# Stick-breaking attention with interleaved projections: where a projection tile stands between the logits pieces of a pair

## The chip, the cores and the metric

The kernel runs on all 8 cores of one Trainium2 chip. Each core works on 2 of the 16 sequences and the cores exchange nothing. The metric is the device time of the slowest core, in microseconds (us). A profile shows one execution on its slowest core; this one is core 5.

## What is computed

A layer norm over x, one wide projection `h = x @ w_in` cut into nine parts of 1024 columns, two parallel branches, a gated merge and a closing layer norm. The part that the change touches is the attention branch with the projections that run beside it:

```
logits = einsum('bqhd,bkhd->bhqk', q * scale, k)        # 128-query blocks, keys up to the block's end
log_not_beta = where(mask, log_sigmoid(-logits), 0)      # mask: strictly causal
later   = reverse cumsum of log_not_beta, exclusive
weights = where(mask, exp(log_sigmoid(logits) + later), 0)
out     = einsum('bhqk,bkhd->bqhd', weights, v)
...
u = c_val * sigmoid(c_gate);  u = causal_depthwise_conv(u)   # the convolution branch
```

16 heads of width 64, sequence length 2048, model width 1024. The kernel never forms the logarithms: it takes s = sigmoid(-logit), runs a cumulative product P over the keys, and the weight is the difference of two neighbours of P.

## The kernel before, in words

**Stages.** For each of the two sequences a core runs: input layer norm, the v projection, the attention stage, the output gates and merge, and the closing layer norm, with barriers between them. The attention stage is the long one: in the profiled execution it lies between about 222 and 1112 us for the first sequence and between about 1740 and 2635 us for the second.

**Chunks and pairs.** The heads are taken two at a time: chunk c (0 to 7) holds two heads, and for each of its 16 query blocks (pair 0 to 15 of the chunk) both heads are worked together. Time runs backwards in the data, so pair 0 has 16 key blocks (2048 keys) and pair 15 has one. A pair's logits come in pieces of up to 512 keys: pairs 0 to 3 have 4 pieces, pairs 4 to 7 have 3, pairs 8 to 11 have 2, pairs 12 to 15 have 1.

**A pair through the engines.**
- TensorE (PE) makes the logits of a piece for both heads (L691, two matmuls, `lg`), for the first piece with two mask matmuls more (L697). There are four logits banks, `lq`, that is two pieces of two heads. The matmul of a bank waits until ScalarE has read what was in it (`s_sig`), so the third piece of a pair waits for the sigmoids of its first piece, and the fourth for those of the second.
- ScalarE (ACT) takes the sigmoid of each piece and head into `PiX` (L837). There are 4 `PiX` buffers, two pairs' worth: the first sigmoid of a head waits until GpSimd has differenced the same head of two pairs earlier (`s_sub`).
- VectorE (DVE) scans each head's row once all of its pieces are there (L1009, a cumulative product).
- GpSimd (POOL) takes the difference of neighbours into `wb` in bf16 (L552).
- SyncE (SP) issues one transposing DMA for each head (L435, `wb` to `wT`).
- PE multiplies the transposed weights with v three pairs later (L713, into the one bank `pv`), and DVE gates the result (L1001), between its scans of the two heads of the pair that is then current. The matmuls of L713 wait for that gating of the pair before.

**The tiles between.** Beside each chunk runs other work, cut into tiles of 128 x 512 outputs: q, k and z of the next chunk, the two halves `ug` and `uv` of the convolution's input (all of them 8 matmuls, L599 when called from the attention loop into `po`), and the convolution `cv` (9 matmuls, L669). `turn_table` deals these tiles to heads by a share of the work; in each chunk pairs 0 to 12 have one to three tiles. The tiles use two banks in turn, `pj`, so a tile waits until the tile two earlier has been read: by ACT for q, k (L801), ug (L808) and cv (L816 and L819), by ACT and then DVE for z (L808, L964) and uv (L971).

**What sets the order.** `pair_steps` writes out the order of a pair: its logits pieces and its tiles. PE and ACT both walk this list in order. DVE takes the tiles that stand ahead of a pair's last logits piece (`EARLY`) before the scan of the pair's first head, and the tiles behind it (`LATE`) between the scans of its two heads, ahead of the gating. GpSimd's and SyncE's own lists are ordered by turn and not by this list. GpSimd's turn of a head holds the weight loads that have come due (L385), the spread of the convolution's weights (L517), the running sums over cv tiles (L527, L530) and the difference L552. SyncE's turn holds the write of a cv tile (L417), the write and four reads of the convolution's input (L421, L427) and the transposing DMA (L435).

Of the kernel before, what the change touches and what calls it, by code (L numbers as in the profile page):

```python
# [57 lines left out]
def pieces_of(n):  # L58
    return (item_len(n) + 511) // 512
# [34 lines left out]
def pair_steps(P):  # L94

    tiles = TURN[2 * P] + TURN[2 * P + 1]
    steps = []
    for p in range(pieces_of(2 * P)):
        if p >= 2 and tiles:
            steps.append(("tile", tiles[0]))  # L100
            tiles = tiles[1:]
        steps.append(("qk", p))
    return steps + [("tile", tile) for tile in tiles]


STEPS = [pair_steps(P_) for P_ in range(NP)]
EARLY, LATE = [], []
for steps_ in STEPS:
# [1040 lines left out]
```

## Time and profile before

| | us |
|---|---|
| median of two timed runs (3137.84 and 3235.41) | 3186.63 |
| the profiled execution, its own time | 3085.72 |
| its span, core 5 (the other cores: 3052.0 to 3078.9) | 3084.1 |
| PE busy | 2226.5 |
| DVE busy | 2054.6 |
| GpSimd busy | 1857.6 |
| ACT busy | 1219.7 |

Busy time is a sum over the whole span. In the attention stages no engine is busy throughout, so the chain of waits is read along with it. A row of a timeline gives the start, the duration, the engine, the line and operation, what is written from what, how many were merged into the row, and in brackets how long the engine had been idle before it and what released it.

### The profile page before, as it was taken

Reading aid. Unit: us, or ns where it says so; the run is one execution under the profiler, and the core shown is the slowest. Engines: PE = TensorE matmul, PEld = TensorE weight load, DVE = VectorE, ACT = ScalarE, POOL = GpSimd, SP = SyncE. Lnnn points to the kernel's source line nnn. Section 1 sums busy time; section 2 is a strip of 40 time slices with the busy share of each in tenths; the row PEclk is TensorE's granted clock in tenths of the full one; section 3 lists DMA queues with packets and bytes.
Section 4 is the critical chain, followed back from the end, with each engine's and each line's share of the span. In section 5 each row is a group of like instructions: output and inputs, shape, how many; then the busy total and the mean of one; then the engine's idle time right before and its main releaser. Section 6 shows DMA issues by size and latency. Waiting matters only on the chain.

```text
span 3084.1 us, 49036 instructions; the slowest of 8 cores (3052.0 to 3084.1 us)
## 1 busy us (share of the span) xinstructions
PE 2226.5 (72%) x14792; PEld 1047.1 (34%) x14792; DVE 2054.6 (67%) x1856; ACT 1219.7 (40%) x2217; POOL 1857.6 (60%) x1133
## 2 busy tenths in 40 slices
PE   4487777776787679896517877777777775898953
PEld 3463333333333234342106333333333322343421
DVE  4519878878887843525973388878878886444178
ACT  1324444444444334312342345444444443343132
POOL 1417778778777943343653368769768779233436
PEclk9998888888888789998757888888888876899986
DMA  3338669769758767643142487579669758776242
GB/s 91 59 32 121 106 108 136 111 102 135 119 98 126 126 170 140 120 38 124 77 167 29 52 129 126 96 115 140 106 104 137 110 108 131 171 143 93 25 150 96
DMA packets 827936, 336.82 MB, mean 109 GB/s; under 512 B 762628, under 2 KB 791300, under 8 KB 827686
## 3 DMA queue, kind: packets, MB, share of 16 engines
q1 hardware_dynamic: 640486, 283.34, 44.5%
q0 software_dynamic: 187200, 50.34, 17.2%
q8 instruction: 132, 2.16, 0.3%
q14 instruction: 118, 0.97, 0.1%
HBM read 182.59 MB, written 58.72 MB: 78 GB/s over the span
## 4 chain that ended last, share of the span: by engine, by line
PE 40%; issue 16%; DVE 16%; POOL 12%; DMA 9%; SPq 4%; ACT 2%; POOLq 1%; DVEq 1%; ACTq 0%
PE po L599 14%; PE lg L599 12%; DVE U L1009 7%; POOL U L552 7%; DMA U<-U 6%; PE po L669 3%; PE lg L641 3%; PE lg L691 3%; PE po L713 2%; SPq L435 2%; DMA U<-x 2%; ACT U L837 1%; SPq L427 1%; POOL ws L385 1%; POOL R L517 1%
## 5 line engine op out<-in xcount | busy, mean ns | idle before, releaser
L1009 DVE TENSOR_TENSOR_SCAN U<-U,po 128x1536 f32<-128x1536 f32 (+15 forms) x512 | 1224.9, 2417 | 261.1 <-ACT U L837 261.0
L552 POOL TENSOR_TENSOR U<-U 128x1536 bf16<-128x1536 f32 (+15 forms) x512 | 1018.0, 2001 | 408.8 <-DVE U L1009 328.9
L837 ACT ACTIVATE U<-lg 128x512 f32<-128x512 f32 (+3 forms) x1280 | 608.5, 542 | 753.6 <-POOL U L552 545.8
L599 PE MATMUL po<-hT,ws 128*128 128x512 bf16 x2976 | 780.4, 413 | 16.4 <-DVE R L971 12.9
L691 PE MATMUL lg<-U 64*128 64x512 bf16 (+3 forms) x1280 | 288.2, 389 | 236.1 <-ACT U L837 231.3
L599 PEld LDWEIGHTS po<-hT,ws 128*128 128x128 bf16 x2976 | 285.5, 104 | 409.8 <-issue 160.4
L713 PE MATMUL po<-U,R 128*64 128x128 bf16 x4352 | 204.3, 248 | 193.4 <-DMA U<-U 135.5
L599 PE MATMUL lg<-hT,ws 128*128 128x512 bf16 x1120 | 260.8, 388 | 32.1 <-SPq L369 17.5
L713 PEld LDWEIGHTS po<-U,R 128*64 128x64 bf16 x4352 | 160.1, 126 | 291.6 <-issue 290.2
L385 POOL DMA_DIRECT2D ws<-w_in x144 | 130.3, 908 | 188.3 <-PE lg L599 90.0
L691 PEld LDWEIGHTS lg<-U 64*128 64x128 bf16 x1280 | 72.4, 94 | 402.9 <-issue 372.6
L669 PE MATMUL po<-R 128*128 128x512 bf16 x576 | 176.0, 463 | 45.6 <-POOL R L517 19.2
L599 PEld LDWEIGHTS lg<-hT,ws 128*128 128x128 bf16 x1120 | 111.3, 100 | 172.4 <-issue 46.1
L971 DVE TENSOR_TENSOR R<-po,sg 128x512 bf16<-128x512 f32 x64 | 154.3, 2410 | 3.1 <-PE po L599 3.1
L758 PE MATMUL lg<-U 128*128 128x512 bf16 x352 | 94.8, 433 | 77.8 <-DVE R L1084 70.4
L628 PE MATMUL lg<-identb,U 128*128 128x128 bf16 x256 | 32.4, 306 | 162.9 <-POOL U L496 155.1
L496 POOL TENSOR_TENSOR U<-U 128x1024 bf16<-128x1024 f32 x32 | 78.3, 2453 | 116.2 <-DVE U L950 83.6
L517 POOL TENSOR_TENSOR R<-mask,wP 128x1152 bf16<-128x1152 bf16 x64 | 135.5, 2119 | 0.2
L590 POOL TENSOR_TENSOR R<-R,U 128x1024 f32<-128x1024 f32 x32 | 75.2, 2350 | 99.9 <-DVE R L1078 99.9
L1053 DVE TENSOR_TENSOR U<-lg,sg 128x512 f32<-128x512 f32 x44 | 30.4, 692 | 127.8 <-PE lg L599 68.8
L669 PEld LDWEIGHTS po<-R 128*128 128x128 bf16 x576 | 61.1, 113 | 144.7 <-issue 108.9
L594 POOL TENSOR_TENSOR R<-R,U 128x1024 f32<-128x1024 f32 x32 | 81.9, 2563 | 46.1 <-DVE R L1107 46.1
(123 smaller groups left out, 2628.8 us busy)
## 6 DMA issues: line engine op xcount, KB each, us to landing
ws<-w_in POOLq DMA_DIRECT2D x144, 256.0 KB, 8.2
U<-x SPq DMA_DIRECT2D x64, 512.0 KB, 4.2
conv_rows<-R SPq DMA_DIRECT2D x64, 256.0 KB, 3.0
U<-conv_rows SPq DMA_DIRECT2D x64, 256.0 KB, 6.0
y<-R SPq DMA_DIRECT2D x32, 512.0 KB, 2.6
U<-U SPq DMA_TRANSPOSE x512, 3.6
u_phases<-R SPq DMA_DIRECT2D x16, 512.0 KB, 6.9
R<-u_phases SPq DMA_DIRECT2D x64, 128.0 KB
```

Source lines behind the costliest of these rows:

```text
L385: e.dma_start(out=ws3[i % NWS], in_=w_spec(i).rearrange("(k p) n -> p k n", p=128)).then_inc(s_w[i % NWS], 16)
L517: e.tensor_tensor(out=Wc[g % NWC].rearrange("p (d b n) -> p d b n", d=ND, b=NPH), in0=free_ap(mask32[:, :], 0, [[0, ND], [0, NPH], [1, 32] ...
L552: e.tensor_tensor(out=wb[g % NWB][:, 0:L], in0=PiX[g % NPIX][:, 0:L], in1=PiX[g % NPIX][:, 1:L + 1], op=ALU.subtract).then_inc(s_sub, 1)
L599: ins = e.matmul(out=acc, lhsT=wt[:, kc, :], rhs=rhs3[:, kc, t4 * 512:(t4 + 1) * 512], start=(kc == 0), stop=(kc == NCH - 1))
L641: ins = e.matmul(out=acc[:, j4 * 128:(j4 + 1) * 128], lhsT=hT3[:, kc, tb_ * 128:(tb_ + 1) * 128], rhs=wt[:, kc, :], start=(kc == 0), stop= ...
L669: ins = e.matmul(out=acc, lhsT=Wc[g % NWC][:, d * 128:(d + 1) * 128], rhs=uP[c % 2][:, t4, d:d + NTAU], start=(d == 0), stop=(d == ND - 1))
L691: ins = e.matmul(out=lq[(nqk + h) % 4][:, 0:mm], lhsT=qT[cb][hs, col0:col0 + 128], rhs=kT[cb][hs, c0:c0 + mm], start=True, stop=(arg > 0))
L713: ins = e.matmul(out=pv[hs, 0:128], lhsT=vrev3[:, qb + j, c * 128 + h * 64: c * 128 + (h + 1) * 64], rhs=wT[(g + h) % NWT][:, j * 128:(j + ...
L758: ins = e.matmul(out=PP[(2 * tb + half) % 6], lhsT=mT3[:, kc, tb * 128:(tb + 1) * 128], rhs=wo[half][:, kc, :], start=(kc == 0), stop=(kc ...
L837: e.activation(out=PiX[g % NPIX][:, 1 + arg * 512: 1 + arg * 512 + m], in_=lq[nqk % 4][:, 0:m], func=AF.Sigmoid, scale=-0.125).then_inc(s_ ...
L971: e.tensor_tensor(out=free_ap(uW, t4 * 128, [[1, 128], [NTAU, NPH]]), in0=pacc.rearrange("p (t a) -> p t a", a=NPH), in1=sg[SGI[s, "ug", c ...
L1009: e.tensor_tensor_scan(out=PiX[ib][:, 1:L + 1], data0=PiX[ib][:, 1:L + 1], data1=zb, initial=1.0, op0=ALU.mult, op1=ALU.max).then_inc(s_sc ...
```

## The change

In `pair_steps` the test that lets a tile stand ahead of a logits piece becomes stricter by one piece. Before, a tile was put ahead of the third and ahead of the fourth piece of a pair; now only ahead of the fourth. What is not placed there follows the last piece, as it did before.

```diff
     for p in range(pieces_of(2 * P)):
-        if p >= 2 and tiles:
+        if p >= 3 and tiles:
             steps.append(("tile", tiles[0]))
             tiles = tiles[1:]
         steps.append(("qk", p))
```

Pairs 0 to 3 of a chunk keep one tile ahead of their fourth piece, where they had two tiles ahead of their last pieces; pairs 4 to 7 have none ahead of their third and last piece, where they had one. Pairs 8 to 15 are unchanged. The number of instructions, their shapes and the tiles' own order stay the same.

PE, pair 0 of chunk 3 in the first sequence, with the rows on either side: `lg` are logits pieces, `po2` and `po3` are tiles, L713 is the product with v. Before:

```order
L713 MATMUL po0<-U,R1 64x128 x8
L691 MATMUL lg0<-U 128x512 x2
L697 MATMUL lg0<-negmask,identb 128x128 x2
L691 MATMUL lg1<-U 128x512 x2
L599 MATMUL po2<-hT,ws3 128x512 x8
L691 MATMUL lg0<-U 128x512 x2
L669 MATMUL po3<-R2 128x512 x9
L691 MATMUL lg1<-U 128x512 x2
L599 MATMUL po2<-hT,ws3 128x512 x8
L713 MATMUL po0<-U,R1 64x128 x6
```

and now:

```order
L713 MATMUL po0<-U,R1 64x128 x8
L691 MATMUL lg0<-U 128x512 x2
L697 MATMUL lg0<-negmask,identb 128x128 x2
L691 MATMUL lg1<-U 128x512 x2
L691 MATMUL lg0<-U 128x512 x2
L599 MATMUL po2<-hT,ws3 128x512 x8
L691 MATMUL lg1<-U 128x512 x2
L669 MATMUL po3<-R2 128x512 x9
L599 MATMUL po2<-hT,ws3 128x512 x8
L713 MATMUL po0<-U,R1 64x128 x6
```

The third piece (the second `lg0`) follows the second at once, the q tile moves behind it, and the cv tile (L669) moves behind the last piece.

ACT, pair 2 of the same chunk (its last piece has 256 keys). Before:

```order
L837 ACTIVATE U<-lg0 128x512 x2
L837 ACTIVATE U<-lg1 128x512 x2
L801 ACTIVATE U<-po2 128x512
L837 ACTIVATE U<-lg0 128x512 x2
L816 ACTIVATE R2<-po3,cvec 128x512
L819 ACTIVATE R2<-po3,cvec 128x512
L837 ACTIVATE U<-lg1 128x256 x2
```

and now:

```order
L837 ACTIVATE U<-lg0 128x512 x2
L837 ACTIVATE U<-lg1 128x512 x2
L837 ACTIVATE U<-lg0 128x512 x2
L801 ACTIVATE U<-po2 128x512
L837 ACTIVATE U<-lg1 128x256 x2
L816 ACTIVATE R2<-po3,cvec 128x512
L819 ACTIVATE R2<-po3,cvec 128x512
```

The sigmoids of the third piece stand ahead of the q tile's copy, and those of the last piece ahead of the two readings of the cv tile.

DVE, pairs 3 and 4 of the chunk (scans of 1664 and 1536 keys; L971 is the uv tile, L1001 the gating). Before:

```order
L1009 SCALAR_TENSOR_TENSOR U<-U,po 128x1664
L971 TENSOR_TENSOR R<-po,sg 128x128x4
L1009 SCALAR_TENSOR_TENSOR U<-U,po 128x1536
L1001 TENSOR_TENSOR R<-po,U 128x128
L1009 SCALAR_TENSOR_TENSOR U<-U,po 128x1536
```

and now:

```order
L1009 SCALAR_TENSOR_TENSOR U<-U,po 128x1664
L1009 SCALAR_TENSOR_TENSOR U<-U,po 128x1536
L971 TENSOR_TENSOR R<-po,sg 128x128x4
L1001 TENSOR_TENSOR R<-po,U 128x128
L1009 SCALAR_TENSOR_TENSOR U<-U,po 128x1536
```

The uv tile's product moves from ahead of the scan of pair 4's first head to behind it. GpSimd's and SyncE's own orders are the same in both kernels.

## Rows read from the trace of the kernel before

**Rows 1.** The page's groups: busy us, mean ns of one, idle before, releaser.
```profile
L1009 DVE TENSOR_TENSOR_SCAN U<-U,po 128x1536 f32<-128x1536 f32 (+15 forms) x512 | 1224.9, 2417 | 261.1 <-ACT U L837 261.0
L552 POOL TENSOR_TENSOR U<-U 128x1536 bf16<-128x1536 f32 (+15 forms) x512 | 1018.0, 2001 | 408.8 <-DVE U L1009 328.9
...
L691 PE MATMUL lg<-U 64*128 64x512 bf16 (+3 forms) x1280 | 288.2, 389 | 236.1 <-ACT U L837 231.3
```

**Rows 2.** Timeline of DVE, chunk 3 of the first sequence and the next chunk's start.
```profile
556.51 4.42 DVE L1009 TENSOR_TENSOR_SCAN U<-U,po 128x2048 f32<-128x2048 f32 x1 [8.51 <-ACT U L837]
...
571.84 4.14 DVE L1009 TENSOR_TENSOR_SCAN U<-U,po 128x1920 f32<-128x1920 f32 x1
577.94 3.89 DVE L1009 TENSOR_TENSOR_SCAN U<-U,po 128x1792 f32<-128x1792 f32 x1 [1.96 <-ACT U L837]
...
604.73 3.09 DVE L1009 TENSOR_TENSOR_SCAN U<-U,po 128x1408 f32<-128x1408 f32 x1 [2.84 <-ACT U L837]
...
666.26 4.42 DVE L1009 TENSOR_TENSOR_SCAN U<-U,po 128x2048 f32<-128x2048 f32 x1 [8.04 <-ACT U L837]
```

**Rows 3.** Timeline of PE in the same chunk, pairs 0, 2, 3 and 5.
```profile
547.94 0.61 PE L691 MATMUL lg<-U 64*128 64x512 bf16 x2
548.48 3.59 PE L599 MATMUL po<-hT,ws 128*128 128x512 bf16 x8
...
552.33 2.12 PE L669 MATMUL po<-R 128*128 128x512 bf16 x9
...
571.63 0.58 PE L691 MATMUL lg<-U 64*128 64x512 bf16 x1 [4.55 <-ACT U L837]
572.17 3.92 PE L669 MATMUL po<-R 128*128 128x512 bf16 x9
...
577.98 0.65 PE L691 MATMUL lg<-U 64*128 64x512 bf16 x2 [0.96 <-ACT U L837]
578.56 1.90 PE L599 MATMUL po<-hT,ws 128*128 128x512 bf16 x8
...
602.26 0.48 PE L691 MATMUL lg<-U 64*128 64x384 bf16 x1 [4.39 <-ACT U L837]
...
606.20 1.14 PE L713 MATMUL po<-U,R 128*64 128x128 bf16 x28
```

**Rows 4.** Timeline of ACT in the same chunk, pairs 0 and 2.
```profile
548.00 2.07 ACT L837 ACTIVATE U<-lg 128x512 f32<-128x512 f32 x4 [2.08 <-PE lg L697]
...
555.24 0.68 ACT L819 ACTIVATE R<-po,cvec 128x512 f32<-128x512 f32 x1
555.81 1.09 ACT L837 ACTIVATE U<-lg 128x512 f32<-128x512 f32 x2
...
570.89 1.58 ACT L837 ACTIVATE U<-lg 128x512 f32<-128x512 f32 x3 [5.40 <-POOL U L552]
...
577.45 1.15 ACT L837 ACTIVATE U<-lg 128x256 f32<-128x256 f32 x3
```

**Rows 5.** Timeline of GpSimd in the same chunk, pairs 0 and 2.
```profile
561.14 3.60 POOL L552 TENSOR_TENSOR U<-U 128x2048 bf16<-128x2048 f32 x1 [11.71 <-DVE U L1009]
...
582.03 3.17 POOL L552 TENSOR_TENSOR U<-U 128x1792 bf16<-128x1792 f32 x1 [2.46 <-DVE U L1009]
```

**Rows 6.** The chain of waits in the same chunk, pair 4's transposing DMA.
```profile
611.84 10.72 DMA U<-U
```

**Rows 7.** Windows: busy PE, PEld, DVE, ACT, POOL; PEclk, DMA share, GB/s.
```profile
600.00:605.00 5.00, 2.74 (x7) 1.00 (x8) 2.16 (x2) 3.48 (x7) 4.99 (x4) 0.50 1.38 244
...
610.00:615.00 5.00, 5.00 (x49) 2.42 (x49) 4.81 (x5) 2.56 (x6) 4.98 (x5) 1.00 0.95 196
```

**Rows 8.** Timeline of DVE in chunks 0 and 7 of the first sequence.
```profile
227.99 8.73 DVE L1009 TENSOR_TENSOR_SCAN U<-U,po 128x2048 f32<-128x2048 f32 x2 [6.62 <-ACT U L837]
...
1060.98 2.82 DVE L1009 TENSOR_TENSOR_SCAN U<-U,po 128x1280 f32<-128x1280 f32 x1 [8.88 <-ACT U L837]
```

**Rows 9.** Timeline of PE in chunk 7, pair 6.
```profile
1055.13 4.00 PE L669 MATMUL po<-R 128*128 128x512 bf16 x9 [8.28 <-POOL R L517]
```

## The prediction

> **What bounds the kernel now.** I read the page's groups first, then the gaps of VectorE (DVE) over a chunk, then the same stretch on the other engines, and the chain of waits last. The reader should see in the groups that DVE's scans stand still for 261.1 us, always for ScalarE's (ACT's) sigmoids, GpSimd's differences for 328.9 us for those scans, and TensorE's (PE's) logits matmuls for 231.3 us, for sigmoids too [rows 1]. So nobody is busy throughout: the attention stage is a ring. A difference frees a buffer for a sigmoid, a pair's sigmoids let its scan start, the scan lets the next difference start.
>
> The ring is cut once in each of the 8 chunks of a sequence. In chunk 3 DVE starts its first long scan at 556.51 after 8.51 us of idleness; the first scan of chunk 4 follows 109.75 us later, at 666.26 [rows 2]. In between DVE waits for sigmoids ahead of pair 2 (1.96) and of pair 5 (2.84) [rows 2]. GpSimd waits 11.71 us at the chunk's start and 2.46 at pair 2 [rows 5]; around pair 5 it is busy for 4.99 of 5 us and 4.98 of 5 us [rows 7], so DVE's wait there delays nobody. Later the chain of waits goes through one transposing DMA of pair 4 that takes 10.72 us from 611.84 [rows 6], then over PE to the chunk's end. What counts is when the sigmoids of pair 0 and of pair 2 are complete, and whether the chain carries the gain on.
>
> **Pair 0, the chunk's start (saves 2.1 us).** Before: the second piece's logits end at 548.55, the q tile takes 3.59 from 548.48, the cv tile 2.12 from 552.33 [rows 3]. ACT reads the cv tile twice, the second time for 0.68 from 555.24; only then come the last piece's sigmoids at 555.81, 1.09 for two [rows 4], and the scan at 556.51 [rows 2]. Now the third piece follows the second at once. That adds a wait: its matmuls need the first piece's banks, and ACT's first four sigmoids run from 548.00 for 2.07 [rows 4], 0.52 each, so the second bank is free at 549.04, 0.5 after PE gets there. (The nearest row of such a wait is 0.96, at 577.98 [rows 3], and nothing is the other end.) The q tile queues behind it. Third piece 0.6 from 549.04, q tile 3.6: 553.2. ACT copies the tile (0.6) while the last piece is made, and takes one sigmoid (0.55): the scan starts near 554.4, against 556.51. The cv tile and its readings lie behind, beside a scan of 4.42.
>
> **Pair 2 (saves 1.4 us more).** Its sigmoids wait for a difference of pair 0 until 570.89 [rows 4]; PE has waited 4.55 us at the third piece, goes on at 571.63, does the cv tile from 572.17 in 3.92, then the last piece; ACT reads the cv tile and reaches the last piece at 577.45 [rows 3, 4], and the scan starts at 577.94 [rows 2], 7.05 after the release. The q tile had been done ahead of the wait. Now it comes behind it: release to the end of the third piece 1.28 as before, q tile 3.6 at the slow clock, its copy 0.6, the last piece's first sigmoid and the step to DVE 0.5: 5.95, a gain of 1.1. At the fast clock (1.90 for the tile, 578.56 [rows 3]) it would be 2.8, but DVE caps it: the scan before this one lasts from 571.84 for 4.14 [rows 2], so 1.96 can be won. From below it is nothing, were the moved tile to cost all that the cv tile did. I take 1.4, nearer to the slow case.
>
> **Pairs 3 to 7 (nothing).** Pair 5's scan comes earlier by about what ACT's cv readings take, 1.3, but GpSimd has work left over there [rows 7]. DVE's uv products in pairs 4 and 7 move from ahead of the first head's scan to behind it: same engine, same sum.
>
> **Does the chain carry it on?** At the DMA of 611.84 four things meet: the difference of pair 4, the reading of pair 5's cv tile (which SyncE writes out just ahead), the write of the convolution's input, and the product with v of pair 1, which frees the DMA's target. All must come 3.5 us earlier or have slack. The product ended at 606.20 + 1.14 = 607.34 [rows 3], 4.5 us ahead of the DMA [rows 6]. It will hardly come earlier: PE's wait at pair 5 ends at 602.26, now about 598.7, and behind it PE has the cv tile (3.9) that it used to do ahead of that wait, then the other tile (2.7, clock rising) and the product: about 606.5. The DMA wants to start at 608.3, so some 2 us of slack are left of 4.5. It fits, and I count 3.5 for a chunk. Chunk 4 starts out of nearly the same gap (8.04 [rows 2]), and I take the six chunks 1 to 6 as alike, since they hold the same list of tiles.
>
> **Chunk 0** starts at 227.99 [rows 8], with PE at the fast clock and no cv tile. The cut is a ug tile of 1.90, less the new wait and a sigmoid: 1.0, and half a microsecond in pair 2. I take 1.5 for the first sequence and 2.2, as in the other chunks' start, for the second.
>
> **Chunk 7** has a different hole: DVE waits 8.88 us ahead of pair 6, until 1060.98 [rows 8], because the third piece stands behind a cv tile (1055.13, 4.00) which itself waits 8.28 for its weights from GpSimd [rows 9], while GpSimd then waits for the scan. Now the third piece goes ahead of that tile and the first head's scan runs in the hole. The second head's scan still follows the gating, whose product with v stands behind the cv tile; it comes about 3.5 earlier, not 8.9, and GpSimd, with one difference (2.3) already done, up to 5.8. I take 4.7, between them.
>
> **The clock.** Eight tile matmuls took 3.59 in one place and 1.90 in another [rows 3]; the granted clock was 0.50 (1.2 GHz) from 600 to 605, after a wait of 4.39, and 1.00 (2.4 GHz) from 610 to 615 [rows 3, 7]. The change takes tiles out from ahead of waits, so PE idles longer there; the sums above use the slow times behind each wait. The Trainium skill, "TensorE: Matmul & The Clock Gate", section "Why this matters for your kernels", says that idle gaps between bursts of matmuls drop the clock and are to be avoided; that speaks against this change. By that rule the trace agrees that the clock falls, but the gaps were long enough for it already. Rival 3 is what it comes to if the longer gaps do cost.
>
> **Sum.** Six chunks of 3.5 are 21.0; with 1.5 and 4.7 the first sequence gains 27.2, with 2.2 and 4.7 the second 27.9. Together 55.1 of the profiled execution's 3085.72 (its span 3084.1 and 1.6 around it): 3030.6, say 3030, or 1.8% less. The timed runs shown (median 3186.63) lie 1.7 to 4.8% above this execution; my number is on its scale.
>
> **Rivals.**
> 1. *The gain is swallowed at pair 4's DMA.* If the cv reading, the product with v or the DMA's own 10.72 us keep their place, chunks 1 to 6 give nothing; chunks 0 and 7 remain, 1.5 + 2.2 + 4.7 + 4.7 = 13.1: 3073. For it: the four conditions meet within some 2 us, and the DMA share of 1.38 at 600 to 605 [rows 7] shows loaded queues. Against it: the chain enters that DMA from GpSimd's difference.
> 2. *More than counted.* PE's wait at pair 2 shrinks, since the release comes 2.1 earlier and PE has one tile more to do ahead of it; if the clock then stays up there, pair 2 gives its 1.96, and a burst behind a later wait may gain a microsecond as well: some 1.5 a chunk, 18 in 12 chunks, 3012.
> 3. *PE takes over, slower.* PE filled its waits of pairs 2, 3, 5 and 6 with tiles (two of the waits are the 4.55 and 4.39 of [rows 3]). If these four tiles end on the path, each costs 1.90, together 7.6 less the 3.5 saved: 4.1 in each of 12 chunks, +49, less the 13 of chunks 0 and 7: 3122; at the slow clock (3.59 each) 14.4 less 3.5, +131 less 13: 3203. It decides from the point where PE's product with v ends later than SyncE's DMA wants it, when the 2 us of slack are gone. For it: the skill's rule, and that PE is the engine with the most busy time. Against it: PE has waits of over 4 us twice in a chunk [rows 3]. I put it at 3130.
> 4. *It does nothing*, since every wait is refilled at once: 3086. The order shows that the last sigmoids do stand earlier, and the hole of chunk 7 speaks against it.
>
> **How the numbers follow.** Forecast 3030 (3010 to 3055): 0.56. Rival 1: 0.17. Rival 2: 0.14. Rival 3: 0.08. Rival 4: 0.05. Two per cent, about what a measurement of this kernel can tell from no change, is 61.7 us, so the border lies at 3024: about 0.22 of the forecast's chance and all of rival 2 fall beyond it, 0.36 faster. Rival 3 is at 1.4% at its likeliest and passes 2% (3147) in a part of its chance, 0.04 slower. The rest, 0.60, lies within. The range takes in rivals 1, 2 and 4 and the near end of rival 3: 2990 to 3105.
>
> **What would show it.** Right: DVE's idle time at a chunk's start falls from 8.5 to about 6.4, at pair 2 from 1.96 to about half a microsecond, the period of a chunk from 109.75 to about 106; PE's waits for sigmoids grow beyond 231.3; the hole of 8.88 in chunk 7 goes and GpSimd's waits for scans (328.9) shrink. Wrong: an unchanged period with a longer wait of the gating or of the transposing DMA (rival 1); gating waits that grow by several us a chunk with a lower mean clock (rival 3).

## The result

The changed kernel is faster by about 1%: its time is 0.9898 of the one before (95% interval 0.988 to 0.9917), some 31 us. The medians of all timed executions are 3057.36 us (11) and 3088.35 us (10). The ratio and its interval are taken from fast executions alone; the slow ones, over 1.5% above the kernel's fastest or with the cores of one die longer at a lower clock, are left out, and by their length both known ahead of the prediction, 3137.84 and 3235.41, are slow. The profiled execution took 3056.41 against 3085.72. Its span is 3054.8 on core 1; the mean of the eight cores' spans fell from 3068.0 to 3040.6, by 27.5 us. The forecast was 55.1. The direction is right and the size about half, so the question is which steps gave less, and why.

**The groups of the page, after** (against [rows 1]; the row of L599 is new here):

```profile
L1009 DVE TENSOR_TENSOR_SCAN U<-U,po 128x1536 f32<-128x1536 f32 (+15 forms) x512 | 1216.7, 2408 | 183.3 <-ACT U L837 182.8
L552 POOL TENSOR_TENSOR U<-U 128x1536 bf16<-128x1536 f32 (+15 forms) x512 | 1018.1, 2001 | 369.9 <-DVE U L1009 275.6
...
L599 PE MATMUL po<-hT,ws 128*128 128x512 bf16 x2976 | 774.7, 414 | 10.1 <-DVE R L971 6.7
L691 PE MATMUL lg<-U 64*128 64x512 bf16 (+3 forms) x1280 | 305.4, 390 | 238.2 <-ACT U L837 230.2
```

The scans' waits for sigmoids fell by 78 us, the differences' waits for scans by 53, and the profiled execution by only 29. So more waiting was removed ahead of the scans than came off the kernel's time. PE's waits for sigmoids did not grow (230.2 against 231.3), though I had said that they would. PE's clock did not suffer either: the cores' mean granted clock is 0.860 to 0.866 (0.857 to 0.864 before), and a tile's matmul takes 414 ns (413 before).

**VectorE's timeline, core 1, first sequence**: the starts of chunks 3, 4 and 5, and the scan of the first head of pair 2 in chunk 4 (against [rows 2]).

```profile
545.35 4.42 DVE L1009 TENSOR_TENSOR_SCAN U<-U,po 128x2048 f32<-128x2048 f32 x1 [6.66 <-ACT U L837]
...
652.26 4.42 DVE L1009 TENSOR_TENSOR_SCAN U<-U,po 128x2048 f32<-128x2048 f32 x1 [6.01 <-ACT U L837]
...
672.24 3.89 DVE L1009 TENSOR_TENSOR_SCAN U<-U,po 128x1792 f32<-128x1792 f32 x1 [0.51 <-ACT U L837]
...
762.66 4.42 DVE L1009 TENSOR_TENSOR_SCAN U<-U,po 128x2048 f32<-128x2048 f32 x1 [6.69 <-ACT U L837]
```

The gap at a chunk's start is 6.0 to 6.7 (8.0 to 8.5 before) and the one at pair 2 is 0.51 (1.96 before): both are near the forecast. But the period of chunk 3 is 652.26 - 545.35 = 106.9 and that of chunk 4 is 762.66 - 652.26 = 110.4, as long as it ever was. One chunk's rows don't settle the sum.

**Stages of a chunk.** I therefore took the same seven points in every chunk from 1 to 6, in both sequences and on all eight cores (96 chunks a kernel), from the start and duration of each instruction in the trace, and averaged. The points are: a, the product with v of the previous chunk's pair 12 (the one ahead of the new chunk's first scan), to the first scan; b, on to the scan of pair 2's first head; c, on to its difference; d, on to the end of the difference of pair 4's second head; e, on to the issue of that head's transposing DMA; f, on to pair 4's product with v; g, on to the next chunk's product with v at which a starts.

| mean us | a | b | c | d | e | f | g | chunk |
|---|---|---|---|---|---|---|---|---|
| before | 9.65 | 21.21 | 4.09 | 26.41 | 3.52 | 10.87 | 34.27 | 110.04 |
| after | 8.14 | 19.58 | 4.07 | 26.41 | 4.80 | 10.67 | 34.10 | 107.76 |

Each line comes from one profiled execution. From the scatter of the 96 chunks I estimate a standard error of at most 0.04 for a and b, 0.07 to 0.14 for e, 0.05 to 0.07 for f and g, and 0.11 to 0.18 for the chunk, here and in the runs below. Differences of 0.2 in e are therefore not told apart.

The start of the chunk gives 1.51 and pair 2 gives 1.63, together 3.14 where 3.5 had been forecast. Then 1.28 of it is lost in e. There GpSimd is done, and SyncE has not yet issued the DMA. With small changes in f and g a chunk gains 2.28, and 12 chunks 27.4. Chunk 7 gained 1.6 in the first sequence and 1.45 in the second (4.7 each forecast), and chunk 0 some 0.3 each (1.5 and 2.2 forecast).

**SyncE's own timeline, core 1**: around pair 4 in chunk 3 (period 106.9) and in chunk 5; each row gives when an issue starts and how long SyncE is held by it; a row of several runs from the start of the first to the end of the last, with what lies between.

```profile
585.97 0.32 SPq L421 DMA_DIRECT2D u_phases<-R  x1
588.38 6.03 SPq L435 DMA_TRANSPOSE U<-U  x2
594.52 0.90 SPq L417 DMA_DIRECT2D conv_rows<-R  x1
595.58 2.30 SPq L427 DMA_DIRECT2D R<-u_phases  x4
...
805.07 0.32 SPq L421 DMA_DIRECT2D u_phases<-R  x1
805.81 7.72 SPq L435 DMA_TRANSPOSE U<-U  x2
813.63 0.56 SPq L417 DMA_DIRECT2D conv_rows<-R  x1
814.35 4.28 SPq L427 DMA_DIRECT2D R<-u_phases  x4
818.78 7.46 SPq L435 DMA_TRANSPOSE U<-U  x1
```

In each row of two transposing DMAs the first is that of pair 3's second head and the second that of pair 4's first head, and the wait for GpSimd's difference lies between them. In chunk 3 the write of the convolution's input (L421) is issued 2.41 ahead of the two, their row lasts 6.03, and the four reads behind take 2.30. In chunk 5 it is issued 0.74 ahead, their row lasts 7.72, and the reads take 4.28. The chain of waits of the same kernel in chunk 5 goes through this queue:

```profile
807.43 2.77 POOL U L552
...
810.33 3.20 SPq L435
...
813.63 0.56 SPq L417
...
814.35 0.57 SPq L427
...
814.97 2.52 SPq L427
...
818.78 10.08 DMA U<-U
```

GpSimd's difference for pair 4's first head ends at 810.20. The DMA of its second head starts at 818.78, when its own difference has long been done. What it waits for is its queue: a transposing DMA of 3.20 (in chunk 3 that one takes 1.50, the write having gone 6.9 ahead of it and not 5.3), a write and four reads, one of which takes 2.52.

### The profile page after: what moved, and what is told of

Same layout as the page of the kernel before. It is cut to its first block, busy times and chain, and to the rows that moved or that the text cites. A ratio compares the mean times of both kernels' runs of the same rounds, so it can differ in the third digit from the quotient of the medians.

```text
span 3054.8 us, 49036 instructions; the slowest of 8 cores (3020.4 to 3054.8 us)
## 1 busy us (share of the span) xinstructions
PE 2246.0 (74%) x14792; PEld 1053.7 (34%) x14792; DVE 2057.6 (67%) x1856; ACT 1223.7 (40%) x2217; POOL 1857.4 (61%) x1133
## 4 chain that ended last, share of the span: by engine, by line
PE 44%; DVE 17%; issue 13%; DMA 9%; POOL 9%; SPq 4%; ACT 2%; DVEq 1%; POOLq 1%; ACTq 0%
PE po L599 17%; PE lg L599 12%; DVE U L1009 7%; DMA U<-U 6%; POOL U L552 5%; PE lg L691 3%; PE po L669 3%; PE lg L641 3%; PE po L713 3%; SPq L435 2%; SPq L427 2%; DMA U<-x 2%; ACT U L837 2%; DVE R L971 1%; DVE R L1084 1%
## 5 line engine op out<-in xcount | busy, mean ns | idle before, releaser
L837 ACT ACTIVATE U<-lg 128x512 f32<-128x512 f32 (+3 forms) x1280 | 594.8, 545 | 564.4 <-POOL U L552 310.7
L599 PE MATMUL po<-hT,ws 128*128 128x512 bf16 x2976 | 774.7, 414 | 10.1 <-DVE R L971 6.7
L691 PE MATMUL lg<-U 64*128 64x512 bf16 (+3 forms) x1280 | 305.4, 390 | 238.2 <-ACT U L837 230.2
L599 PEld LDWEIGHTS po<-hT,ws 128*128 128x128 bf16 x2976 | 294.3, 104 | 411.1 <-issue 145.2
L713 PE MATMUL po<-U,R 128*64 128x128 bf16 x4352 | 196.0, 241 | 164.0 <-DMA U<-U 113.5
L599 PE MATMUL lg<-hT,ws 128*128 128x512 bf16 x1120 | 261.5, 389 | 35.3 <-DMA ws<-w_in 17.8
L713 PEld LDWEIGHTS po<-U,R 128*64 128x64 bf16 x4352 | 152.3, 122 | 268.3 <-issue 268.1
L669 PE MATMUL po<-R 128*128 128x512 bf16 x576 | 183.7, 479 | 22.0 <-POOL R L517 10.3
L599 PEld LDWEIGHTS lg<-hT,ws 128*128 128x128 bf16 x1120 | 111.6, 100 | 176.0 <-issue 50.0
L971 DVE TENSOR_TENSOR R<-po,sg 128x512 bf16<-128x512 f32 x64 | 154.1, 2408 | 0.0
L590 POOL TENSOR_TENSOR R<-R,U 128x1024 f32<-128x1024 f32 x32 | 75.2, 2351 | 106.1 <-DVE R L1078 106.1
L801 ACT ACTIVATE U<-po 128x512 bf16<-128x512 f32 x112 | 66.9, 597 | 134.9 <-PE po L599 134.7
L808 ACT ACTIVATE sg<-po 128x512 f32<-128x512 f32 x120 | 72.0, 600 | 104.3 <-PE po L599 102.9
```

The lines of the kernel that those rows point to most:

```text
L599: ins = e.matmul(out=acc, lhsT=wt[:, kc, :], rhs=rhs3[:, kc, t4 * 512:(t4 + 1) * 512], start=(kc == 0), stop=(kc == NCH - 1))
L669: ins = e.matmul(out=acc, lhsT=Wc[g % NWC][:, d * 128:(d + 1) * 128], rhs=uP[c % 2][:, t4, d:d + NTAU], start=(d == 0), stop=(d == ND - 1))
L691: ins = e.matmul(out=lq[(nqk + h) % 4][:, 0:mm], lhsT=qT[cb][hs, col0:col0 + 128], rhs=kT[cb][hs, c0:c0 + mm], start=True, stop=(arg > 0))
L713: ins = e.matmul(out=pv[hs, 0:128], lhsT=vrev3[:, qb + j, c * 128 + h * 64: c * 128 + (h + 1) * 64], rhs=wT[(g + h) % NWT][:, j * 128:(j + ...
L837: e.activation(out=PiX[g % NPIX][:, 1 + arg * 512: 1 + arg * 512 + m], in_=lq[nqk % 4][:, 0:m], func=AF.Sigmoid, scale=-0.125).then_inc(s_ ...
L971: e.tensor_tensor(out=free_ap(uW, t4 * 128, [[1, 128], [NTAU, NPH]]), in0=pacc.rearrange("p (t a) -> p t a", a=NPH), in1=sg[SGI[s, "ug", c ...
```

## The experiments

All edits are to the changed kernel, whose test is `if p >= 3 and tiles:`. The stage means of all runs stand in one table behind them. Two theories stood at the outset (the texts call them together theory U): (A) the loss in e comes from the uv product of pair 4, which DVE now makes behind a scan, so that the write to memory collides with the transposing DMAs; (B) it comes from pair 5's cv tile, whose later readings hold up SyncE's write L417.

**The change in parts: pairs 0 to 3 alone, pairs 4 to 7 alone.**

```
e1_new_in_long_pairs:          if p >= (3 if pieces_of(2 * P) == 4 else 2) and tiles:
e2_new_in_three_piece_pairs:   if p >= (2 if pieces_of(2 * P) == 4 else 3) and tiles:
```

> Pairs 0 to 3 of each chunk are ordered as in the changed kernel, pairs 4 to 7 as in the kernel before. Theory U (the missing gain is lost because the tiles of pairs 4 and 5 now come late to SyncE, so that the second transposing DMA of pair 4 starts 1.3 us later behind GpSimd's difference): the gains of pairs 0 and 2 stay (-1.5 and -1.6 a chunk), the 1.3 us loss goes, a chunk's period is about 106.7 against 110.0 before and 107.8 changed; chunk 7 loses what it won at its pair 6. Ratio to the kernel before about 0.987. Rival Q (the DMA queues are loaded and swallow any earlier start, wherever the tiles stand): the 1.3 us stay lost, ratio 0.991 or above.

> The complement: pairs 0 to 3 as before, pairs 4 to 7 as changed. Theory U: no gain at a chunk's start and at pair 2, and the tiles of pairs 4 and 5 come late, so a chunk is the same or up to 1.3 us longer than before (110 to 111.3); chunk 7 keeps a gain of 1 to 2 us at pair 6. Ratio 0.999 to 1.004. Rival Q: nothing moves at the DMA, as it was not started earlier: 110.0 a chunk, ratio 0.999. Rival P (pair 5's earlier scan carries part of the gain): below 0.997.

The first measured 0.9913 (0.9868 to 0.9958), the second 0.9956 (0.992 to 0.9991). The intervals overlap, and by its ratio alone the first would fit rival Q; the stages speak more clearly. The first keeps the gains of a and b and loses only 0.22 in e, where rival Q keeps the whole loss, so its chunk of 106.89 is 0.9 shorter than that of the whole change, but its chunk 7 is 2.4 to 2.8 longer than before (119.14 and 120.31 against 116.79 and 117.54). The second leaves a and b as they were, shortens chunk 7 by 4.1 and 3.6, and loses nothing in e. It did something that was not expected: a chunk is 1.01 shorter than before (109.03), with 0.56 of it in g and 0.24 in e, where 110 to 111.3 had been expected. That is rival P, which said below 0.997. So the loss in e belongs to neither part alone: it takes the earlier scans of the one and the later uv product of the other. The loss in chunk 7 is the long pairs'.

**Which of the two tiles: uv of pair 4, or cv of pair 5.**

```
e3_uv_of_pair4_early:   if p >= (2 if P % 16 == 4 else 3) and tiles:
e4_cv_of_pair5_early:   if p >= (2 if P % 16 == 5 else 3) and tiles:
```

> The changed kernel, but pair 4's first tile (uv in chunks 0 to 6) stands ahead of its third piece again, so VectorE multiplies it ahead of the first head's scan and SyncE can write the convolution's input earlier. Theory U with the write as its cause: the uv product ends some 3 us earlier relative to GpSimd's difference, the second transposing DMA of pair 4 comes up to 1.3 us earlier, ratio to before about 0.986. If the late cv reading of pair 5 is the cause instead, nothing changes against the changed kernel: ratio 0.990.

> The changed kernel, but pair 5's first tile (cv in chunks 1 to 6) stands ahead of its third piece again; ScalarE reads it ahead of GpSimd's difference of pair 4, so SyncE never waits to write it out. Theory U with the cv reading as its cause: SyncE's write comes right behind the first transposing DMA of pair 4 and the second one up to 1 us earlier; ratio about 0.987. If the convolution's input is the cause: at most 0.3 us a chunk, ratio 0.989 to 0.990.

They measured 0.9888 (0.9842 to 0.9934) and 0.9886 (0.9836 to 0.9935), which does not tell them apart, nor from the change itself. Stage e does: 3.54 with uv early, 3.99 with cv early, 4.80 with neither. So uv early gives back all of the loss, and cv early 0.81 of 1.28, more than the 0.3 at most that had been expected if the convolution's input is the cause. I counted, against the end of the difference of pair 4's first head (when its transposing DMA can go), where the write L421 is issued and what follows, over the same 96 chunks:

| mean us | uv product ends | write L421 issued | first transposing DMA's issue takes | over 2.4 in | second one starts |
|---|---|---|---|---|---|
| before | -10.4 | -7.9 | 1.7 | 5 of 96 | 6.2 |
| after | -5.7 | -5.6 | 2.55 | 48 of 96 | 7.5 |
| after, the write under 5.5 ahead | | | 2.93 | 45 of 64 | 8.1 |
| after, the write over 5.5 ahead | | | 1.8 | 3 of 32 | 6.3 |
| e3, uv of pair 4 early | -9.0 | -7.8 | 1.7 | 5 of 96 | 6.2 |
| e4, cv of pair 5 early | -6.2 | -6.1 | 2.1 | 27 of 96 | 6.7 |
| e2, pairs 4 to 7 alone | -7.1 | -7.1 | 1.6 | 3 of 96 | 6.0 |

Theory A holds. The issue of pair 4's first transposing DMA takes over 2.4 us 45 times in 64 where the write goes less than 5.5 us ahead, and 3 times in 32 where it goes earlier; the four reads then take 4.0 and not 3.1. With cv early 37 of 96 chunks have the write that late, and 23 of these the long issue; that run shifts the timing a little, and this is part of how it helps. The reading of cv itself comes at +2.0 in the run of pairs 4 to 7 alone, as late as in the changed kernel (+2.1, before -1.65), and e is 3.28 there. So a late reading of cv is not enough for the loss, and theory B falls as its cause; whether it adds to it once the write is late was not shown.

The delay enters one DMA earlier. The transposing DMA of pair 3's second head is issued 4.3 us ahead of the same point, that is 1.3 behind the write (3.5 behind it before), and takes 2.39 to issue where it took 1.61. In 47 of the 48 chunks in which pair 4's first takes over 2.4, this one takes over 2.0, and in 13 of the other 48. It is not that pair 4's waits for the write's data: these had landed ahead of its issue in 39 of the 48.

In the run with uv early (core 3, chunk 5) VectorE makes the product ahead of a scan, and SyncE's queue behind it is short:

```profile
797.44 2.43 DVE L971 TENSOR_TENSOR R<-po,sg 128x512 bf16<-128x512 f32 x1
799.50 3.46 DVE L1009 TENSOR_TENSOR_SCAN U<-U,po 128x1536 f32<-128x1536 f32 x1
```

```profile
800.37 0.39 SPq L421 DMA_DIRECT2D u_phases<-R  x1
803.85 6.02 SPq L435 DMA_TRANSPOSE U<-U  x2
810.55 0.36 SPq L417 DMA_DIRECT2D conv_rows<-R  x1
811.06 2.70 SPq L427 DMA_DIRECT2D R<-u_phases  x4
```

The write now has 3.48 to itself ahead of the transposing DMAs' row (0.74 in chunk 5 above), and that row is 6.02 long, not 7.72.

**VectorE's order alone.** PE and ACT keep the changed order; only DVE takes the uv product of pair 4 ahead of the scan.

```diff
+    if len(EARLY) % 16 == 5 and LATE[-1][0][0] == "uv":
+        EARLY[-1].append(LATE[-1].pop(0))
```

> Tensor and scalar engines ordered exactly as in the changed kernel; only VectorE takes pair 4's uv product ahead of the scan of that pair's first head, as before. If it is the late product, and with it the late write of the convolution's input, that slows SyncE's next transposing DMA: the write comes more than 6 us ahead of the end of GpSimd's difference of pair 4's first head in nearly all chunks, and the stretch from the second head's difference to its transposing DMA falls from 4.8 to about 3.6, a chunk of 1 to 6 lasts about 106.6. If tile positions on TensorE cause it, the stretch stays at 4.8 and the chunk at 107.8.

Its one execution took 3035.45 us; e is 3.82 and the chunk 106.61, near those with the tile moved on all engines (3.54 and 106.47), while the reading of cv stays at +2.1. DVE's place for the product is the cause, not PE's place for the tile.

**Both losses mended.** uv of pair 4 early, and in chunk 7 the old order for pairs 0 to 3.

```
e6_uv_early_and_chunk7_long_old:
        if p >= (2 if P % 16 == 4 or (P >= 112 and P % 16 < 4) else 3) and tiles:
```

> As the changed kernel with pair 4's first tile ahead of its third piece, and pairs 0 to 3 of chunk 7 ordered as before the change. Theory: in chunk 7 pair 2 has a single tile, which the change moves from ahead of TensorE's wait to behind it (2 us of new idleness on VectorE), while pair 6 gains as forecast. Then the stretch from chunk 7's start to its last scan is about 113 (117.2 before, 115.6 changed), the other chunks 106.5 as in the run with pair 4's uv early; about 51 us less than before in all, ratio 0.984. If chunk 7's loss came from elsewhere, 115.5 for that stretch and ratio 0.986 to 0.987.

It measured 0.9839 (0.982 to 0.9858), median 3031.59. The interval lies below that of the change (each against the kernel before), so it beats both kernels. Chunk 7 is 112.68 and 113.28 (115.21 and 116.09 with the change). What is lost there in the changed kernel can be seen at pair 2 of chunk 7, first sequence, on PE and DVE of core 1:

```profile
997.58 0.58 PE L691 MATMUL lg<-U 64*128 64x512 bf16 x1 [5.42 <-ACT U L837]
998.10 3.93 PE L669 MATMUL po<-R 128*128 128x512 bf16 x9
```

```profile
1003.87 3.89 DVE L1009 TENSOR_TENSOR_SCAN U<-U,po 128x1792 f32<-128x1792 f32 x1 [2.02 <-ACT U L837]
```

and in the mended kernel (core 5), whose scans of that pair follow without a gap (the second of the first row's two is that of pair 2's first head):

```profile
988.86 7.91 DVE L1009 TENSOR_TENSOR_SCAN U<-U,po 128x1920 f32<-128x1920 f32 x2
996.69 0.25 DVE L1001 TENSOR_TENSOR gS<-po,U 128x128 bf16<-128x128 f32 x1
996.88 3.87 DVE L1009 TENSOR_TENSOR_SCAN U<-U,po 128x1792 f32<-128x1792 f32 x1
```

Pair 2 of chunk 7 holds a single tile. Before, it stood ahead of the third piece, that is ahead of PE's wait of 5.42, and was made in it; the change puts it ahead of the fourth piece, behind the wait, where its 3.93 delay the piece that completes the scan.

**Pair 0 and pair 2, each alone, to share out a and b.**

```
e9_pair0_only:    if p >= (3 if P % 16 == 0 else 2) and tiles:
e10_pair2_only:   if p >= (3 if P % 16 == 2 else 2) and tiles:
```

> The kernel before, with only pair 0 of each chunk ordered as in the changed kernel. Theory: the two gains are separate terms. The stretch from a chunk's start to its first scan falls from 9.65 to about 8.1, the one from there to pair 2's scan stays 21.2, and a chunk of 1 to 6 lasts about 108.5 against 110.0. If one gain is only passed on by the other, the second stretch grows and the chunk stays at 110.

> The kernel before, with only pair 2 of each chunk ordered as in the changed kernel. Theory: the first stretch stays 9.65, the second falls from 21.2 to about 19.6, a chunk of 1 to 6 lasts about 108.4; in chunk 7 the single tile of pair 2 now stands behind TensorE's wait, so the stretch from chunk 7's start to its last scan grows by about 2 from 117.2 to 119. If the second does not happen, chunk 7's loss in the changed kernel has another cause.

The profiled executions took 3066.99 and 3073.82. Pair 2 alone was expected to bring b to 19.6 and the chunk to 108.4; it is 20.20 and 109.16. Pair 0 alone gives 1.53 in a and gives 0.23 back in b; pair 2 alone gives 1.01 in b, and together they give 1.63 there. The 0.6 more comes as rival 2 said. PE's wait at pair 2's third piece, as a mean over the 96 chunks, is 4.54 before, 5.62 with pair 2 alone and 1.78 with the whole change; the q tile behind it takes 3.50 with pair 2 alone and 2.26 with the whole change (1.90 in the middle one). 1.90 is what the tile takes at the higher of the two clocks [rows 3], so behind the shorter wait PE makes it at that clock in most chunks. In chunk 7 pair 2 alone costs 1.7 and 2.25 (118.52 and 119.79), which settles the reading above, and pair 0 alone 0.6 and 0.5 more.

**No tile at all between the pieces of pair 0, and pair 2's tile ahead of the third piece** (both on top of e6).

```
e7_pair0_no_tile_between:
        if p >= (4 if P % 16 == 0 and P < 112 else
                 2 if P % 16 == 4 or (P >= 112 and P % 16 < 4) else 3) and tiles:
e8_pair2_tile_ahead_of_third:
        if (p == 2 if P % 16 == 2 and P < 112 else
            p >= (2 if P % 16 == 4 or (P >= 112 and P % 16 < 4) else 3)) and tiles:
```

> As the previous run, and in chunks 0 to 6 pair 0 has all its logits pieces first and all three tiles behind them. Theory (a tile is paid for where it stands between a wait's end and a pair's last piece): VectorE's first scan of a chunk no longer waits for the q tile's 3.6 us at the slow clock, only for ScalarE's sigmoids, so the stretch from the chunk's start to the scan falls from 8.1 to about 5.0, and the chunk by 2 to 3 us more, unless TensorE, now with three tiles behind the last piece, becomes late for pair 1 and pair 2 (then pair 2's wait grows and the gain is given back there). Ratio about 0.976 without that, 0.984 with it.

> As the run before the previous one, but in pair 2 the q tile stands ahead of the third piece, where TensorE waits anyway, and nothing ahead of the fourth. Theory: the stretch from the first scan of the chunk to pair 2's scan falls from 19.6 by what VectorE still waits there, at most 0.4 us, as VectorE's own scans then bound it at about 19.25. Rival (position does not matter once one tile has gone): no change from 19.6.

The first measured 0.9829 (0.9811 to 0.9847), no different from e6. It wins 2.96 more in a (5.14 against 8.10) and gives 3.09 back in b. VectorE's timeline of that run, core 7, chunk 4, says where:

```profile
640.07 4.42 DVE L1009 TENSOR_TENSOR_SCAN U<-U,po 128x2048 f32<-128x2048 f32 x1 [3.63 <-ACT U L837]
...
646.99 0.29 DVE L1001 TENSOR_TENSOR gS<-po,U 128x128 bf16<-128x128 f32 x1 [2.49 <-PE po L713]
...
652.05 4.16 DVE L1009 TENSOR_TENSOR_SCAN U<-U,po 128x1920 f32<-128x1920 f32 x1 [0.45 <-ACT U L837]
```

The gating (L1001) stands between the two scans of pair 0 and waits 2.49 for a product with v, which stands behind three tiles on PE. The second variant (profiled execution 3035.99) moves the one tile that pair 2 has between its pieces, the q tile, ahead of the wait; b is 19.52 against 19.62, so next to nothing is left to win there.

**The product with v ahead of the other tiles.** On top of e7, PE makes pair 0's product with v behind the first of the late tiles.

```diff
-    return steps + [("tile", tile) for tile in tiles]
+    late = [("tile", tile) for tile in tiles]
+    if P % 16 == 0 and 0 < P < 112:
+        return steps + late[:1] + [("pv", 0)] + late[1:]
+    return steps + late
```

> As the run with no tile between the pieces of pair 0, and in chunks 1 to 6 TensorE makes the product with v behind the first of pair 0's three tiles and not behind the last. Theory: the 3 us won there at the chunk's start were given back because VectorE's gating waited for the product behind three tiles (2.5 us) and then for the sigmoids of pair 1 (0.4). Without that the stretch from first scan to pair 2's scan falls from 22.7 to 20 to 20.5, the chunk from 106.6 to 104 to 104.5, ratio about 0.974 to 0.976. Rival: TensorE, a tile later for pair 1 and 2, is itself what holds pair 2's scan; then the stretch stays near 22.5 and the ratio at 0.983.

It measured 0.9814 (0.9747 to 0.988), which can't be told from e7's. The gating's wait is gone, but b is 22.68, as with e7 (22.71): the wait has moved to pair 1's sigmoids, as VectorE's timeline shows (core 7, chunk 4; the scan's line is L1019 here and the sigmoids' L847).

```profile
649.64 4.42 DVE L1019 TENSOR_TENSOR_SCAN U<-U,po 128x2048 f32<-128x2048 f32 x1 [3.63 <-ACT U L847]
...
661.87 4.16 DVE L1019 TENSOR_TENSOR_SCAN U<-U,po 128x1920 f32<-128x1920 f32 x1 [3.30 <-ACT U L847]
```

PE has three tiles to do between pair 0's pieces and pair 1's, and what is not put ahead of pair 0's scan delays pair 1's. With these three where they are, PE holds pair 1. Whether it helps to move the tile that pair 1 itself keeps ahead of its last piece was not tried.

**The stage means of all runs** (columns as above; the last two are chunk 7, from its start to its last scan, in the two sequences).

| mean us | a | b | d | e | g | chunk | chunk 7 |
|---|---|---|---|---|---|---|---|
| before | 9.65 | 21.21 | 26.41 | 3.52 | 34.27 | 110.04 | 116.79, 117.54 |
| after | 8.14 | 19.58 | 26.41 | 4.80 | 34.10 | 107.76 | 115.21, 116.09 |
| e1 | 8.16 | 19.54 | 26.42 | 3.74 | 34.18 | 106.89 | 119.14, 120.31 |
| e2 | 9.61 | 21.20 | 26.41 | 3.28 | 33.71 | 109.03 | 112.72, 113.98 |
| e3 | 8.14 | 19.61 | 26.41 | 3.54 | 33.89 | 106.47 | 115.07, 115.53 |
| e4 | 8.13 | 19.65 | 26.41 | 3.99 | 33.96 | 106.81 | 115.24, 115.81 |
| e5 | 8.14 | 19.57 | 26.41 | 3.82 | 33.87 | 106.61 | 114.86, 116.25 |
| e6 | 8.10 | 19.62 | 26.41 | 3.67 | 33.87 | 106.53 | 112.68, 113.28 |
| e7 | 5.14 | 22.71 | 26.44 | 3.56 | 33.90 | 106.61 | 112.81, 113.07 |
| e8 | 8.08 | 19.52 | 26.43 | 3.84 | 33.93 | 106.70 | 112.66, 113.02 |
| e9 | 8.12 | 21.44 | 26.41 | 3.54 | 34.33 | 108.82 | 117.38, 118.07 |
| e10 | 9.65 | 20.20 | 26.41 | 3.70 | 34.30 | 109.16 | 118.52, 119.79 |
| e11 | 5.14 | 22.68 | 26.45 | 3.48 | 33.80 | 106.50 | 112.44, 112.55 |

Stage d, where GpSimd has its differences one behind the other, is 26.4 in every kernel: there GpSimd sets the pace, and the change can only start it earlier.

## Why the prediction was half right

**Pair 0 (forecast 2.1, measured 1.51).** The mechanism is as told. PE's rows of core 1, chunk 3, show the third piece next to the second, then the q tile of 3.60 and only behind it the last piece (against [rows 3]):

```profile
539.42 1.07 PE L691 MATMUL lg<-U 64*128 64x512 bf16 x2 [0.20 <-ACT U L837]
540.43 3.60 PE L599 MATMUL po<-hT,ws 128*128 128x512 bf16 x8
...
544.49 2.12 PE L669 MATMUL po<-R 128*128 128x512 bf16 x9
```

The new wait and the third piece together take 1.2 (from the second piece's end at 539.22 to the tile at 540.43), where I had counted 1.1: the row shows a wait of 0.20, and its two matmuls last 1.07 and not 0.6. What was mis-sized is mostly the start: stage a of the chunk that I read was 10.01, the mean over 96 is 9.65. The remaining 0.23 is in the new stage, 8.14 where the forecast makes it 7.9.

**Pair 2 (forecast 1.4, measured 1.63).** DVE's wait fell to 0.51 and GpSimd's at pair 2 from 2.46 [rows 5] to 0.49 (chunk 3, core 1):

```profile
549.98 3.60 POOL L552 TENSOR_TENSOR U<-U 128x2048 bf16<-128x2048 f32 x1 [9.87 <-DVE U L1009]
...
568.90 3.17 POOL L552 TENSOR_TENSOR U<-U 128x1792 bf16<-128x1792 f32 x1 [0.49 <-DVE U L1009]
```

On PE the wait at the third piece is 2.08, not 4.55, and the tile behind it is made in 2.95 (2.26 in the mean over all chunks), not the 3.6 of the slow clock that I had counted:

```profile
560.48 0.37 PE L691 MATMUL lg<-U 64*128 64x512 bf16 x1 [2.08 <-ACT U L837]
560.78 2.95 PE L599 MATMUL po<-hT,ws 128*128 128x512 bf16 x8
```

So a part of rival 2 came true. PE's longer idleness, the premise of the sentence on the Trainium skill ("TensorE: Matmul & The Clock Gate", "Why this matters for your kernels"), did not come about: its waits for logits stayed as long in sum and its clock as high as before, and at pair 2 the wait shrank. The run with pair 2 alone shows the other case: with a wait of 5.62 the q tile behind it takes 3.50, with one of 1.78 it takes 2.26, and b is 0.62 longer.

**Pairs 3 to 7 (forecast nothing) and "does the chain carry it on?" (forecast: all of it).** This is the step that failed in chunks 1 to 6. "DVE's uv products move from ahead of the first head's scan to behind it: same engine, same sum" is true for DVE and wrong for the kernel, as a result that comes later can hold up another engine. The uv product is what SyncE's write of the convolution's input waits for. Its end moved from 10.4 to 5.7 us ahead of the point where pair 4's first transposing DMA is ready, and the write then stands close ahead of the transposing DMAs, whose issue takes longer. I had named the write as one of the four things that must come earlier or have slack, and worked out only the product with v and the reading of cv. It cost 1.28 of 3.14. Rival 1 named the right place and, of the three causes that it lists, none that was shown to make the loss (the late cv reading alone does not); it held for two fifths of the gain and not for all. The nothing is wrong in the other direction too: pairs 4 to 7 alone shorten a chunk by 1.01, 0.56 of it in g. With the whole change g gains only 0.17; why the rest does not add up was not followed and stays open.

**Chunk 0 (forecast 1.5 and 2.2, measured 0.3 each).** From PE's first logits matmul to the first scan (mean of the cores) it went from 6.66 to 7.20 in the first sequence and from 7.37 to 6.88 in the second; from that scan to the start of chunk 1 it went from 95.56 to 94.71 and from 95.22 to 95.37. So the cut of 1.0 at the start, forecast for the first sequence, did not come. Why this stretch grew there was not followed up with a run and stays open.

**Chunk 7 (forecast 4.7, measured 1.6 and 1.45).** The hole ahead of pair 6 closed. Pairs 4 to 7 alone give 4.1 and 3.6, a little under the forecast: the cv tile still keeps the product with v, and DVE's gating waits where its scan had waited [rows 8, 9] (PE and DVE, core 1; the second scan of DVE's first row is that of pair 6's first head):

```profile
1040.37 4.00 PE L669 MATMUL po<-R 128*128 128x512 bf16 x9 [4.70 <-DMA R<-u_phases]
```

```profile
1033.98 5.79 DVE L1009 TENSOR_TENSOR_SCAN U<-U,po 128x1408 f32<-128x1408 f32 x2
1046.08 0.29 DVE L1001 TENSOR_TENSOR R<-po,U 128x128 bf16<-128x128 f32 x1 [6.31 <-PE po L713]
```

What I left out is pair 2 of the same chunk. I took pairs 0 to 3 to hold two tiles or more everywhere, as the description of the change does, while in chunk 7 pair 2 holds one (pair 1 too), and that of pair 2 moved from ahead of the wait to behind it: 1.7 to 2.25 lost. Pair 0's new order, with 0.6 and 0.5, costs something there too. Together they are what the long pairs alone lose in chunk 7 (2.35 and 2.77).

**The sum.** 12 x 2.28 + 3.0 + 0.6 = 31.0, where the mean span fell by 27.5; the difference lies outside the stages followed. It falls short of 55.1 by 24: the loss in e makes 12 x 1.28 = 15.4 of that, chunk 7 6.4, chunk 0 3.1 and the two pairs 12 x 0.36 = 4.3, and c, f and g gave 12 x 0.39 = 4.7 the other way.

**The rivals.** Rival 3 (PE takes over) did not come in this change. In e7 and e11, one step further on, it is PE's tiles that hold pair 1, and what is won at the chunk's start is given back. Rival 4 (nothing) is excluded by the interval.

## What to carry to other kernels

A tile of filler work that fits into an engine's wait costs nothing there; between the wait's end and the piece that completes the next stage it delays that piece by its whole length, and the next stage's slack decides what of it is lost (of 3.93 some 1.7 to 2.25 here). So count the tiles that each pair really holds, for where there is only one, a rule that moves it one piece back moves it across the wait. When an instruction changes its place on its own engine at no cost, follow who waits for its result: here it was a write to memory on the queue that also carries the transposing DMAs. And read a stage over all chunks and cores before its gain is multiplied by twelve.

## What the hardware showed

How long the issue of a transposing DMA holds SyncE depends on what went ahead of it on the queue. In chunks 1 to 6 of the changed kernel it takes between 1.1 and 2.0 us on average at most heads, 7.0 for pair 4's second head, which stands behind the four reads (6.6 before), and 2.6 for the head after it (3.0 before). For pair 4's first head it is 1.7 before and 2.55 in the changed kernel, spread from 1.4 to 4.4 and not in two groups, with five chunks at 5.5 to 6.7. It was over 2.4 in 45 of 64 cases with the 512 KB write L421 issued less than 5.5 us ahead, in 3 of 32 with it farther off (changed kernel), and in 3 to 15 of 96 in the kernels where the write never comes that near. Between 5.5 and 8.5 us ahead I see no dependence. The transposing DMA that directly follows the write slows first (2.39 against 1.61), and pair 4's is slow where this one is. The write's data had mostly landed by then (39 of 48). What the write and the transposing DMAs share that slows the issue was not tried.
